# Expert stage: gate(b), down(b - 1), up(b) on TensorE, with two buffers for the gathered rows' halves

### Which function is being tuned?

```python
def expert_block(args):
    xb, e = args
    a = xb @ w_gate[e].astype(xb.dtype)      # 128x1024 @ 1024x512
    u = xb @ w_up[e].astype(xb.dtype)        # 128x1024 @ 1024x512
    return (jax.nn.silu(a) * u) @ w_down[e].astype(xb.dtype)   # 128x512 @ 512x1024

y_buf = lax.map(expert_block, (x_buf, blk_expert)).reshape(P, d)
```

### What was edited?

The order on TensorE becomes gate(b), down(b - 1), transposes of the rows of b + 1, up(b). The transposes of the gated result of b - 1 go between the two pieces of gate(b). The halves of the gathered rows get two buffers, used in turn. The loads, and the lists of ScalarE and VectorE, follow the new order. The rounding of a piece still waits for `used` of the piece four earlier.

```diff
--- before.py
+++ after.py
@@ -2623,7 +2623,7 @@
         raw = [first[:, r, :] for r in range(4)] + [more[:, r, :] for r in range(2)]
         w = Halves(nc, ctx, "ex_w", [P, PART, PIECE])
         xg = ctx.enter_context(nc.sbuf_tensor("ex_xg", [P, 2, D], FP32))
-        X = Halves(nc, ctx, "ex_X", [P, KD, P])
+        X = Halves(nc, ctx, "ex_X", [P, 2, KD, P])
         sg = ctx.enter_context(nc.sbuf_tensor("ex_sg", [P, FE], FP32))
         ac = ctx.enter_context(nc.sbuf_tensor("ex_ac", [P, FE], FP32))
         A = Halves(nc, ctx, "ex_A", [P, KE, P])
@@ -2639,8 +2639,10 @@
             if b >= ALWAYS:
                 return N_STATIC + 6 * (b - ALWAYS) + 2 * kind
             if kind == DOWN:
-                return min(6 * b + 8, N_STATIC - 2)
-            return max(6 * b - 2, 0) + 2 * kind
+                return min(6 * b + 6, N_STATIC - 2)
+            if kind == UP:
+                return 6 * b + 2
+            return max(6 * b - 2, 0)
 
         def wait_used(eng, kind, b):
             eng.wait_ge(used, nth(kind, b) + 2)
@@ -2677,13 +2679,13 @@
 
                 for b in range(N_EXPERT):
                     load(GATE, b, b)
-                    load(UP, b, b)
                     if b:
                         load(DOWN, b - 1, b - 1)
+                    load(UP, b, b)
                 e = sync.value_load(experts[0:1, 0:1], min_val=0, max_val=N_EXPERT - 1)
                 load_of(e, GATE, N_EXPERT)
+                load(DOWN, N_EXPERT - 1, N_EXPERT - 1)
                 load_of(e, UP, N_EXPERT)
-                load(DOWN, N_EXPERT - 1, N_EXPERT - 1)
                 load_of(e, DOWN, N_EXPERT)
 
                 def further(b):
@@ -2748,7 +2750,7 @@
                         last = pe.transpose(K.ps[:, A_BANK, k * P:(k + 1) * P], ac[:, k::KE], K.ident[:])
                     last.then_inc(a_turned, 1)
 
-                def hidden(kind, b):
+                def hidden(kind, b, between=None):
                     bank = GATE_BANK if kind == GATE else UP_BANK
                     pe.wait_ge(x_lo, b + 1)
                     if b:
@@ -2759,9 +2761,11 @@
                         for j in range(4):
                             k = 4 * c + j
                             cols = slice(j * FE, (j + 1) * FE)
-                            last = three_products(pe, K.ps[:, bank, :], X.hi[:, k, :], X.lo[:, k, :],
+                            last = three_products(pe, K.ps[:, bank, :], X.hi[:, b % 2, k, :], X.lo[:, b % 2, k, :],
                                                   w.hi[:, n % PART, cols], w.lo[:, n % PART, cols], k == 0, k == KD - 1)
                         last.then_inc(used, 1)
+                        if c == 0 and between is not None:
+                            between()
 
                 def down(b):
                     pe.wait_ge(a_lo, b + 1)
@@ -2780,14 +2784,14 @@
 
                 turn_x(0)
                 for b in range(ALWAYS):
-                    hidden(GATE, b)
                     if b:
-                        turn_a(b - 1)
-                    hidden(UP, b)
+                        hidden(GATE, b, lambda: turn_a(b - 1))
+                        down(b - 1)
+                    else:
+                        hidden(GATE, b)
                     if b + 1 < ALWAYS:
                         turn_x(b + 1)
-                    if b:
-                        down(b - 1)
+                    hidden(UP, b)
                 turn_a(ALWAYS - 1)
                 down(ALWAYS - 1)
 
@@ -2810,7 +2814,7 @@
 
                 def x_part(b):
                     act.wait_ge(x_turned, b + 1)
-                    act.activation(X.hi[:].rearrange("p k t -> p (k t)"), K.ps[:, X_BANK:X_BANK + 2, :].rearrange("p b n -> p (b n)"),
+                    act.activation(X.hi[:, b % 2].rearrange("p k t -> p (k t)"), K.ps[:, X_BANK:X_BANK + 2, :].rearrange("p b n -> p (b n)"),
                                    ACT.Copy).then_inc(x_hi, 1)
 
                 def a_part(b):
@@ -2836,17 +2840,19 @@
                 for b in range(ALWAYS):
                     n = nth(GATE, b) + PART
                     round(n)
-                    silu(b)
-                    round(n + 1)
                     if b:
                         a_part(b - 1)
-                    round(n + 2, n + 3)
+                    round(n + 1)
+                    silu(b)
+                    if b:
+                        round(n + 2, n + 3)
+                        y_part(b - 1)
                     if b + 1 < ALWAYS:
                         x_part(b + 1)
                         if b:
                             round(n + 4, n + 5)
-                    if b:
-                        y_part(b - 1)
+                        else:
+                            round(n + 2, n + 3)
                 a_part(ALWAYS - 1)
                 y_part(ALWAYS - 1)
 
@@ -2871,8 +2877,8 @@
 
                 def x_part(b):
                     dve.wait_ge(x_hi, b + 1)
-                    dve.tensor_tensor(X.lo[:].rearrange("p k t -> p (k t)"), K.ps[:, X_BANK:X_BANK + 2, :].rearrange("p b n -> p (b n)"),
-                                      X.hi[:].rearrange("p k t -> p (k t)"), ALU.subtract).then_inc(x_lo, 1)
+                    dve.tensor_tensor(X.lo[:, b % 2].rearrange("p k t -> p (k t)"), K.ps[:, X_BANK:X_BANK + 2, :].rearrange("p b n -> p (b n)"),
+                                      X.hi[:, b % 2].rearrange("p k t -> p (k t)"), ALU.subtract).then_inc(x_lo, 1)
 
                 def a_part(b):
                     dve.wait_ge(a_hi, b + 1)
@@ -2889,15 +2895,22 @@
                 rest(2, 3)
                 for b in range(ALWAYS):
                     n = nth(GATE, b) + PART
-                    rest(n, n + 1)
+                    rest(n)
                     if b:
                         a_part(b - 1)
-                    rest(n + 2, n + 3)
-                    if b + 1 < ALWAYS:
+                        rest(n + 1, n + 2, n + 3)
+                        if b + 1 < ALWAYS:
+                            x_part(b + 1)
+                            rest(n + 4)
+                        gated(b)
+                        if b + 1 < ALWAYS:
+                            rest(n + 5)
+                    else:
+                        rest(n + 1)
                         x_part(b + 1)
-                    gated(b)
-                    if b and b + 1 < ALWAYS:
-                        rest(n + 4, n + 5)
+                        rest(n + 2)
+                        gated(b)
+                        rest(n + 3)
                 a_part(ALWAYS - 1)
 
                 def further(b):
```

### Where does the old version spend its time?

How to read it: one execution, slowest core, us unless ns; L and a number is a source line. 1 busy time by engine, 2 the same in 40 slices (tenths; PEclk the granted TensorE clock), 3 DMA queues, 4 the chain that set the end, 5 groups by cost and what they waited for, 6 DMA issues and landing times. The chain is left out here.

```text
span 3256.8 us, 36382 instructions
## 1 busy us (share of the span) xinstructions
PE 2862.4 (88%) x14277; PEld 2386.6 (73%) x14277; DVE 1580.4 (49%) x1542; ACT 1136.3 (35%) x1297; POOL 707.7 (22%) x587
## 2 busy tenths in 40 slices
PE   6997789999989995999879979998799199999993
PEld 3775557888877782788668879997578178888882
DVE  2888423222223324100021976674431388988986
ACT  4110322111113224221122533333222078778783
POOL 5220133222210001322111214554421200101012
PEclk8998899999999997999989988999799599999997
DMA  3100146222205421332131222221330299999996
GB/s 112 52 19 0 46 180 246 77 70 66 77 36 183 136 96 33 97 97 90 58 114 49 69 94 78 59 81 63 100 94 22 102 384 414 411 417 414 414 412 233
DMA packets 252234, 471.91 MB, mean 145 GB/s; under 512 B 16082, under 2 KB 178242, under 8 KB 226770
## 3 DMA queue, kind: packets, MB, share of 16 engines
q1 hardware_dynamic: 222433, 360.91, 31.3%
q0 software_dynamic: 21328, 78.48, 6.0%
q10 hardware_dynamic: 8352, 30.94, 2.4%
HBM read 378.73 MB, written 91.56 MB: 144 GB/s over the span
## 5 line engine op out<-in xcount | busy, mean ns | idle before, releaser
L2869 DVE TENSOR_TENSOR ex_w_lo<-xT,ex_w_hi 128x2048 fp32r<-128x2048 f32 x132 | 302.3, 2290 | 61.2 <-ACT ex_w_hi L2809 56.8
L2809 ACT ACTIVATE ex_w_hi<-xT 128x2048 fp32r<-128x2048 f32 x132 | 252.9, 1916 | 102.5 <-PE ps L104 58.2
L102 PE MATMUL ps<-hT_hi,ff_w_hi 128*128 128x512 f32 x704 | 277.5, 394 | 11.8 <-POOL hT_lo L322 11.6
L104 PE MATMUL ps<-hT_hi,ff_w_lo 128*128 128x512 f32 x704 | 276.1, 392 | 0.0
L103 PE MATMUL ps<-hT_lo,ff_w_hi 128*128 128x512 f32 x704 | 275.8, 392 | 0.0
L102 PE MATMUL ps<-ex_w_hi,ex_X_hi 128*128 128x512 f32 x528 | 211.0, 400 | 7.0 <-DVE ex_X_lo L2874 7.0
L104 PE MATMUL ps<-ex_w_hi,ex_X_lo 128*128 128x512 f32 x528 | 207.8, 394 | 0.0
L103 PE MATMUL ps<-ex_w_lo,ex_X_hi 128*128 128x512 f32 x528 | 207.3, 393 | 0.0
L444 DVE SCALAR_TENSOR_TENSOR y<-mx_u,par,y 128x1024 f32 x120 | 175.5, 1462 | 17.4 <-DVE y L444 1.2
L102 PE MATMUL ps<-hT_hi,ga_w_hi 128*128 128x512 f32 x448 | 176.7, 394 | 2.9 <-POOL hT_lo L322 2.9
L97 POOL TENSOR_TENSOR ff_w_lo<-ff_w,ff_w_hi 128x1024 fp32r<-128x1024 f32 x44 | 105.2, 2391 | 335.1 <-ACT ff_w_hi L92 335.1
(11 more groups left out here) (456 smaller groups left out, 6857.8 us busy)
## 6 DMA issues: line engine op xcount, KB each, us to landing
xT<-in_w_up_dram SPq DMA_DIRECT2D x66, 1024.0 KB, 9.7
ex_raw<-in_w_gate_dram SPq DMA_DIRECT2D x64, 1024.0 KB, 9.2
xT<-in_w_down_dram SPq DMA_DIRECT2D x64, 1024.0 KB, 9.9
scr_y<-ff_zero POOLq DMA_DIRECT2D x1, 24576.0 KB, 75.8
dn_w<-in_w_down_dram SPq DMA_DIRECT2D x44, 512.0 KB, 3.6
scr_y<-ex_yo POOLq DMA_DIRECT2D x33, 512.0 KB, 8.4
ga_w<-in_w_in_dram SPq DMA_DIRECT2D x28, 512.0 KB, 4.0
ff_w<-in_w_gate_dram SPq DMA_DIRECT2D x22, 512.0 KB, 3.9
```

Of the source, the lines that this page charges most:

```text
L102: pe.matmul(out, w_hi, x_hi, start=start, stop=False)
L104: return pe.matmul(out, w_lo, x_hi, start=False, stop=stop)
L2809: act.activation(w.hi[:, n % PART, :], raw[n % RAW], ACT.Copy).then_inc(rounded, 1)
L2869: dve.tensor_tensor(w.lo[:, n % PART, :], raw[n % RAW], w.hi[:, n % PART, :], ALU.subtract).then_inc(split, 1)
```

### How long did it take before?

| | |
|---|---|
| time, median of 3 runs | 3262.12 us (3260.08 to 3263.55) |
| profiled execution, its own time | 3258.53 us |
| its span | 3256.8 us |
| mean granted TensorE clock | 0.932 |
| TensorE / VectorE / ScalarE / GpSimd busy | 88% / 49% / 35% / 22% |
| expert stage on TensorE | from about 2604 to 3207 us |
| start to start of two products in its steady part | 0.23 us |
| rounding of one piece on ScalarE (L2809), mean | 1.92 us |
| low half of one piece on VectorE (L2869), mean | 2.29 us |

### What happened to the run time?

The edit cost 1.9% of the run time.

| | before | after |
|---|---|---|
| time, median | 3262.84 us (4 runs, 3260.08 to 3268.11) | 3326.99 us (4 runs, 3319.15 to 3329.01) |
| profiled execution, its own time | 3258.53 us | 3329.01 us |
| its span | 3256.8 us | 3327.3 us |
| TensorE / VectorE / ScalarE / GpSimd busy | 88% / 49% / 35% / 22% | 87% / 48% / 34% / 21% |
| expert stage: first product to the start of the last output copy | 598.9 us | 661.1 us |

The change makes the kernel slower: ratio 1.019, 95% interval 1.0169 to 1.0212, 64 us. The stage itself is 62.2 us longer in the two profiled executions; their other 8 us lie ahead of the stage, in code that the change does not touch, and the medians do not show them. (Over the six profiled executions of this document the stage begins anywhere from 2608.4 to 2616.8 us.)

The account below looks back on a forecast made before the run. The prediction took TensorE as the limit of the steady expert stage. Its terms summed 3262 + 67 (stalls) + 25 (clock) - 5 (start) + 1 (end) = 3350 us; it predicted 3345 us, range 3305 to 3385.

Parts of the forecast that it names:

- TensorE is the limit in the steady stage, and no order can gain there: Steady expert stage: TensorE busy for all 72.00 us at full clock, so only the stage's ends can gain.
- The chain from the start of gate(b): Every block: down(b - 1) can start at 8.0 or 8.2 us, TensorE is ready at 6.0; 2.1 us stall, 67 us total.
- the place in line: Every block: down's input passes ScalarE and VectorE behind the piece reusing gate(b)'s first weight buffer; stall 2.1 us.
- the case that A's low half comes in time: Steady blocks: if A's low half comes before gate(b) ends, only 5 us start gain less 1 at the end: 3258 us.
- The gain at the start, 5 us, and 1 us lost at the end: Stage ends: block 1's gate wait mostly covered, about 4 us plus perhaps 1 of low clock; one end hand-over costs 1.
- The clock, 25 us: Behind the repeated stalls: low clock loses some 1.6 us each time, taken for half of the blocks, 25 us.

Follow-up runs that it names:

- the start's edit alone: Kernel before, with two buffers for the gathered rows' halves and, for block 0 alone, block 1's row transposes and split moved ahead of up(0): 3256.34 us.

### Why was the prediction right?

The kernel took 3327 us, 64 us more than before, against 3345 forecast with a range of 3305 to 3385. The main cause of the slowdown is one wait that the new order put into each of 32 blocks: TensorE stands still for the low half of the gated result A, because ScalarE and VectorE each do one weight piece ahead of it, and that piece can only be begun when TensorE has finished half of gate(b). The number that shows it: the steady period went from 17.77 to 19.88 us, 31 times 2.1 = 65 us, and with A moved ahead of that piece on both engines, all else of the change kept, the period was 17.78 us and the kernel took 3258.0 us.

- **TensorE is the limit in the steady stage, and no order can gain there.** Right for this order: with the wait taken away the period is the old one to 0.01 us, TensorE busy 72.00 of 72.00 us. No other order was tried. The DMA engines were busy throughout as well (share 1.01), though neither TensorE nor ScalarE nor VectorE waited for a load.
- **The chain from the start of gate(b): half of gate 2.7 us, rounding 1.92, low half of the piece 2.29, low half of A 0.68, so 2.1 us of waiting, 32 times 67 us.** Right in the mechanism, and in the size to about 0.1 us. In one block of the kernel after, down came 7.9 us after the start of gate(b) (forecast: 8.0 to 8.2) where TensorE was ready at 6.0, so 1.9 us are lost in the wait itself. The period grew by 2.1 us because the first products behind the wait also stand wider apart (0.34 us between the first two), which the forecast did not have; that its 2.1 agrees so closely is in part luck. The 1.76 us that the profile gives as idle is less still, because it counts from a modelled end, 0.16 us behind the start at which the next product would have come.
- **It is the place in line that matters, not the order on TensorE nor the buffers.** The prediction argued this from the program; the runs showed it. With A moved ahead of the piece on VectorE alone the kernel took 3269.3 us, which gives back 58 of 64 us. With A moved ahead on ScalarE alone it took 3404.1 us, 77 us worse: there A's high half was ready early and its low half later still, because VectorE kept the piece first and the piece had been pushed back. With both, 3258.0 us, which is also what the prediction gave for the case that A's low half comes in time. The remaining 11 us between 3269.3 and 3258.0 are for the most part the period of 18.10 against 17.78 us.
- **The gain at the start, 5 us, and 1 us lost at the end.** Right: the start was 5.9 us shorter, and its edit alone, made in the kernel before, brought 3262.2 to 3256.3 us. The end was 2.8 us longer, but 2.1 of that is one more of the repeated waits; 0.5 us was left once A stood first on both engines.
- **The clock, 25 us: the step that was too large.** It was a guess that half of the blocks would pay 1.6 us. It rested on a single case, a wait of 1.86 us at the end of the stage that was followed by a low clock; in the kernel before with the start's edit alone the same wait was not. In the kernel after, the clock stayed at 1.00, that is 2.4 GHz, in all steady blocks but one, whose period was 21.45 instead of 19.83 us: 1.6 us in all instead of 25. This term is the difference between the sum of 3350 us and the 3327 measured; without it the sum gives 3325. With A moved ahead on ScalarE alone, where the waits were 2.65 us, the low clock did come behind 30 of 32 of them, and cost 1.6 us each.

### What carries over to other kernels?

When the order on the limiting engine is changed, follow the small results through the queues of the helper engines: each of them works strictly down its list, and an item that waits for the limiting engine blocks whatever ready work stands behind it. Work out, from the durations in the timeline, the time at which the consumer wants the small result and the time at which the last helper can have it; if the second is later, the difference comes back in every iteration. Put the short, urgent operation ahead of the long one that only fills a buffer, and do so on every engine of the chain: done on ScalarE alone it made this kernel 77 us slower.

### What did the runs show of the hardware?

Repeated waits of TensorE do not all cost clock. With 1.76 us idle in each block of 19.8 us (the kernel after) the granted clock stayed at its upper level (2.4 GHz) in 30 of 31 blocks; with 2.65 us idle in each block of 20.7 us (A ahead on ScalarE alone) it fell to the lower level (1.2 GHz) behind 30 of 32 waits, as a rule for about eight products. But the length of the wait does not decide alone. The wait of 1.86 us in the stage's last block was followed by a fall in the kernel before, and by none in the same kernel with the start's edit alone (clock 1.00 from 3193 to 3203 us). One of 1.41 us, at the same place in all four kernels with the new order, was followed by a fall in three of them and by none in the fourth, the one with waits of 2.65 us. So from one such case it cannot be told whether a new wait will cost clock. What exactly decides was not tried.

That a helper engine does not pass over the item that waits is seen with A ahead on ScalarE alone: VectorE stood idle for 1.24 us with A's high half ready, since a weight piece that was not ready stood first in its list.

The Trainium skill, page "TensorE: Matmul & The Clock Gate", section "Wait — 56ns, not 53.3ns?", has back-to-back products of 512 columns 426.7 ns apart from start to start at the lower clock and 215.7 ns at the upper one. By the start times here the lower one agrees (0.42 to 0.43 us). At the upper one these products, each with its own weight load, stand 0.227 us apart (20 steps in 4.53 us in the kernel before), and the measurement decides; whether the weight load is the reason was not tried.
